# Recurrent mixer on one core: three PSUM copies moved from VectorE to ScalarE, in stages 0, 1 and 3 of the chunked scan

### Which function is being tuned?

```python
def wkv7_scan(r, decay, k, v, kk, a, reverse):
    def step(s, inp):
        r_t, w_t, k_t, v_t, kk_t, a_t = inp
        s = (s * w_t[:, :, None, :]
             - jnp.einsum('bhij,bhj->bhi', s, kk_t)[..., None] * (kk_t * a_t)[:, :, None, :]
             + v_t[..., None] * k_t[:, :, None, :])
        return s, jnp.einsum('bhij,bhj->bhi', s, r_t)
    ...
def rwkv7_mixer(p, lp):
    ...
    w_log = -jax.nn.softplus(-(lp['rwkv_w0'] + jnp.einsum('btdr,drc->btdc', jnp.tanh(wd), lp['rwkv_w_up']))) - 0.5
    decay = jnp.exp(-jnp.exp(w_log))
    a = jax.nn.sigmoid(lp['rwkv_a0'] + jnp.einsum('btdr,drc->btdc', ad, lp['rwkv_a_up']))
    ...
```

### Which lines change?

In stages 0 and 1 the third output of each group (the transposed blocks, `btok_Mrb` part 0 and `ktok`) is copied from PSUM by ScalarE, which first waits for VectorE's work on the same stage and group. In stage 3 the copy into `M2X` goes to ScalarE too, ahead of its two others, and VectorE has nothing left in that stage. TensorE's `batch` follows the two lists of stages, so its stages 1 and 2 now wait for ScalarE as well, and its stage 4 for ScalarE alone. The calls of the sigmoids keep their places in the program.

```diff
-        ACT_STAGES = (3, 4, 5, 7, 8, 10)
-        VECTOR_STAGES = (0, 1, 2, 3, 4, 5, 6, 7, 9, 10)
+        ACT_STAGES = (0, 1, 3, 4, 5, 7, 8, 10)
+        VECTOR_STAGES = (0, 1, 2, 4, 5, 6, 7, 9, 10)
...
                 sa.wait_ge(*rp.at(*k, s, g))
-                if s == 3:
+                if s in (0, 1):
+                    sa.wait_ge(*rv.at(*k, s, g))
+                    m = sa.copy(inner((btok_Mrb[:, h, 0, :], ktok[:, h, :])[s]), quad(o, 192, 128))
+                elif s == 3:
+                    sa.copy(M2X[:, h, 0, :], same(o, 0))
                     sa.copy(sq_c[:, h, :], same(o + 1, 0))
...
                 if s == 0:
                     TT(inner(sq_a[:, h, :]), quad(o, 192, 0), mask_in(up[0]), M)
-                    TT(inner(btok_Mrb[:, h, 1, :]), quad(o, 192, 64), mask_in(up[3]), M)
-                    m = ve.tensor_copy(inner(btok_Mrb[:, h, 0, :]), quad(o, 192, 128))
+                    m = TT(inner(btok_Mrb[:, h, 1, :]), quad(o, 192, 64), mask_in(up[3]), M)
                 elif s == 1:
                     TT(inner(Q[:, h, 0, :]), quad(o, 192, 0), mask_in(up[2]), M)
-                    TT(inner(Mrk[:, h, :]), quad(o, 192, 64), mask_in(up[3]), M)
-                    m = ve.tensor_copy(inner(ktok[:, h, :]), quad(o, 192, 128))
+                    m = TT(inner(Mrk[:, h, :]), quad(o, 192, 64), mask_in(up[3]), M)
...
-                elif s == 3:
-                    m = ve.tensor_copy(M2X[:, h, 0, :], same(o, 0))
```

### What does the profiler show before the change?

One profiled execution on the slowest core, in us unless ns is written; L12 is line 12 of the kernel. 1 busy time (PEld: TensorE's weight loads), 2 busy tenths in 40 slices (PEclk: granted clock), 3 DMA queues, 4 the chain that ended last, 5 costly groups with the idle time before them and its releaser, 6 DMA issues.

```text
span 3530.2 us, 60872 instructions
## 1 busy us (share of the span) xinstructions
PE 3404.7 (96%) x26620; PEld 3214.3 (91%) x26620; DVE 1794.4 (51%) x3152; ACT 981.0 (28%) x1607; POOL 50.7 (1%) x62
## 2 busy tenths in 40 slices
PE   7999999999997999999999999999999879999998
PEld 7999999888776999999999999998887669999998
DVE  5443445664877443333454434456558774333334
ACT  4221223222453321221331212232134633221222
POOL 0000000000000000000000000000000000000000
PEclk9999999999999999999999999999999989999999
DMA  3222121331051212112122221222300512122121
GB/s 138 62 71 76 58 68 62 102 105 63 16 186 48 90 53 80 58 59 73 60 76 73 68 77 54 77 97 68 112 35 21 210 54 66 60 71 62 53 71 62
DMA packets 78456, 264.30 MB, mean 75 GB/s; under 512 B 8738, under 2 KB 8738, under 8 KB 76912
## 3 DMA queue, kind: packets, MB, share of 16 engines
q1 hardware_dynamic: 74640, 248.08, 21.3%
q0 software_dynamic: 3552, 12.34, 1.1%
HBM read 230.50 MB, written 29.88 MB: 74 GB/s over the span
## 4 chain that ended last, share of the span: by engine, by line
PE 91%; DVE 7%; issue 1%; ACT 1%; DMA 0%; SPq 0%; DVEq 0%
PE ps L769 90%; DVE uv L2228 1%; PE ps L1287 1%; DVE rstd L1781 0%; DVE sc L2281 0%; DMA x<-xT 0%; DVE M2X L2010 0%; DVE xab L2217 0%; DVE xab L2218 0%; DVE Mrk L1997 0%; DVE sc L2292 0%; DVE yab L2231 0%; DVE hout L2382 0%; DVE ktok L1998 0%; DVE sums L2235 0%
## 5 line engine op out<-in xcount | busy, mean ns | idle before, releaser
L769 PE MATMUL ps<-hh,wh 128*128 128x384 f32 (+2 forms) x3520 | 1188.1, 338 | 11.4 <-DVE hl L1789 10.3
L769 PE MATMUL ps<-hl,wh 128*128 128x384 f32 (+2 forms) x3520 | 1179.1, 335 | 0.0
L769 PE MATMUL ps<-hh,wl 128*128 128x384 f32 (+2 forms) x3520 | 1178.6, 335 | 0.0
L769 PEld LDWEIGHTS ps<-hh,wh 128*128 128x128 f32 x3520 | 663.2, 188 | 35.6 <-issue 15.9
L769 PEld LDWEIGHTS ps<-hl,wh 128*128 128x128 f32 x3520 | 663.3, 188 | 15.3 <-issue 0.3
L769 PEld LDWEIGHTS ps<-hh,wl 128*128 128x128 f32 x3520 | 663.0, 188 | 14.1
L1415 ACT CAST wh<-wring 128x1024 fp32r<-128x1024 f32 (+2 forms) x372 | 346.2, 955 | 660.8 <-PE ps L769 654.8
L769 PE MATMUL ps<-act_high,wl 128*128 128x384 f32 x1408 | 470.3, 334 | 0.0
L769 PE MATMUL ps<-act_high,wh 128*128 128x384 f32 x1408 | 470.3, 334 | 0.0
L769 PE MATMUL ps<-act_low,wh 128*128 128x384 f32 x1408 | 470.3, 334 | 0.0
L1895 DVE TENSOR_TENSOR silu<-ps,rstd 128x384 f32<-128x384 f32 x176 | 97.9, 556 | 700.2 <-PE ps L769 700.2
(11 more groups left out here) (266 smaller groups left out, 3312.5 us busy)
## 6 DMA issues: line engine op xcount, KB each, us to landing
wring<-wa SPq DMA_DIRECT2D x244, 512.0 KB, 3.6
wring<-wa SPq DMA_DIRECT2D x64, 384.0 KB, 3.1
wring<-wa SPq DMA_DIRECT2D x64, 320.0 KB, 3.0
bias<-bias SPq DMA_DIRECT2D x24, 512.0 KB, 6.3
conv_q_k<-stage SPq DMA_DIRECT2D x28, 384.0 KB, 2.6
kern_rows<-kst POOLq DMA_DIRECT2D x12, 512.0 KB, 3.2
outT<-x SPq DMA_DIRECT2D x2, 3072.0 KB, 10.5
kern<-kern_rows SPq DMA_DIRECT2D x12, 512.0 KB, 7.3
```

The costliest lines, as they stand in the source:

```text
L769: return pe.matmul(out, lhsT, rhs, start=start, stop=stop)
```

### How fast was the old version?

| | before |
|---|---|
| median of 3 runs | 3532.58 us |
| profiled execution | 3532.03 us |
| its span | 3530.2 us |
| TensorE matmul busy | 3404.7 us (96%) |
| VectorE busy | 1794.4 us (51%) |
| ScalarE busy | 981.0 us (28%) |
| granted TensorE clock, mean | 0.99 |
| chain that ended last | TensorE 91%, VectorE 7%, issue 1%, ScalarE 1% |

### Did it help?

Change in run time: +1.1%.

The changed kernel took 3572.93 us (median of 4 runs, 3567.09 to 3577.29), the kernel before 3533.68 us (4 runs) beside it: ratio 1.0109, 95% interval 1.0097 to 1.012, some 39 us slower. The profiled execution took 3577.29 us with a span of 3575.5 us.

The account below looks back on a forecast made before the run. TensorE sets the pace, with short waits for VectorE. Six passes at 3.9 us make 23 us; the third pass may hide some and the fourth gain up to 1 us per layer, leaving about 20: 3553 us, range 3543 to 3560.

Parts of the forecast that it names:

- Sigmoid 0 behind the copies makes product 1 start 2.8 us later in the second pass: Stage 1, second pass: sigmoid 0 ends about 890.2, so product 1 starts near 890.3 instead of 887.52, 2.8 us later.
- Stage 3 starts 3.9 us later, which makes about 20 us in all: Second pass: stage 3 starts about 896.9 instead of 892.98; six passes at 3.9 us give 23 us, about 20 left.
- the third pass hide some of the delay: Third pass of each layer: TensorE already waits for the state steps, which may hide some delay; no separate size given.
- From there everything depends on what came before, so I see nothing that gives it back: From the start of stage 3 on: the 3.9 us delay stays; sigmoid 2 meets no copies and sigmoid 3 had slack.
- The gain from the lighter VectorE, up to 1 us in a pass: Fourth pass: up to 1 us gained per layer; rival: about 1 us in each of eight passes, 3525 us, faster 0.05.
- The copy of stage 3 buys nothing: Stage 3: taking its copy off VectorE was claimed to buy nothing visible, size zero.

### Why was the prediction right in direction and missed the size?

The forecast was 3553 us in a range of 3543 to 3560; the kernel took 3572.93 us. It foresaw slower, and by the right first cause, but with half of the loss.

**Main cause.** ScalarE works through its program in order, and in six of the eight passes its sigmoids 0 and 1 now stand behind three copies each that wait for VectorE. TensorE makes small products 0 to 3 between its groups, product 1 waits for sigmoid 0 and product 2 for sigmoid 1, and during or soon after these waits its granted clock falls to half. The waits cost about 18 us over the six passes and the clock about 22 us: with products of no use in the waits, the sigmoid as late as ever but the clock at 1.00, the kernel took 3551.34 us, against 3572.93 us without them and 3533.25 us for the kernel before.

**Sigmoid 0 behind the copies makes product 1 start 2.8 us later in the second pass: right.** It started 2.77 us later, counted from product 0 (5.93 us against 3.16 us). That the order of ScalarE's program does it, and not the copying, was shown from both sides. With the copies kept but these two sigmoids moved ahead of the copies of groups 1 and 2, the kernel took 3531.23 us, level with before. With no copy moved and only a wait for VectorE's last group put ahead of the two sigmoids it took 3573.98 us.

**Stage 3 starts 3.9 us later, which makes about 20 us in all: right at full clock, a little large.** With the clock kept up by the products of no use it was 3.4 us: from product 0 to stage 3 12.00 us (900.84 - 888.84) against 8.62 us before (892.98 - 884.36). From product 0 of one pass to that of the next 3.1 us were left. The forecast let the third pass hide some of the delay. Up to product 3 it hid none: 15.81 us from product 0 (946.21 - 930.40) against 12.14 us before (934.93 - 922.79). All six passes came to 18.1 us.

**"From there everything depends on what came before, so I see nothing that gives it back": the step that failed.** Little was given back, but something was added that the sum had no term for. It priced everything behind the delay with durations from rows at the granted clock 1.00, and with the idle time that the sum itself foresaw that clock was lost. In the second pass TensorE ran for 16 us at 0.50 right after the wait of 2.70 us, and product 1 took 2.07 us in place of 1.12. The Trainium skill, "TensorE: Matmul & The Clock Gate", in its part on the HAM clock gate, says that the throttled state is the default and that activity releases it, at 1.2 and 2.4 GHz. The granted clocks of 0.50 and 1.00 here agree with the two levels; the release came late, as TensorE was busy for 9.38 of 9.40 us at 0.50 before the clock rose. The term that the sum lacked was 21.6 us (3572.93 - 3551.34), as large as the one that was counted.

**The gain from the lighter VectorE, up to 1 us in a pass: not seen.** With all three copies off VectorE and the two sigmoids ahead of the copies of groups 1 and 2, TensorE's wait for VectorE ahead of stage 3 (4.6 us in eight places before) is gone, yet the ratio is 0.9995 (0.9986 to 1.0004). In the second pass TensorE waits 0.49 us for sigmoid 0 instead, and stage 3 starts within 0.12 us of where it did.

**The copy of stage 3 buys nothing: right.** Moved alone it gave 3532.97 us, ratio 0.9998 (0.9988 to 1.0007), so it costs nothing either.

### What carries over to other kernels?

Before work is moved to an engine that is 28% busy, look at what stands behind it in that engine's program: here two sigmoids of 0.69 us in each of six passes stood behind the moved copies, and the next TensorE product hung on each. When a sum foresees that TensorE will stand idle in a place where it had been kept busy, price the time after the idle stretch at the lower clock too, as a second case, and look at granted clock by stage, not at its mean (0.99 before and 0.981 after). Moved copies and the place of what follows them are to be tried together: with the sigmoids a few instructions earlier the same move cost nothing, though it gained nothing either.

### What did the runs show of the hardware?

- A wait of 2.70 us of TensorE in the changed kernel's second pass, after 10 us in which it was busy for 9.66, was followed by 16 us at the granted clock 0.50, in the last 9.4 us of which TensorE was busy for 9.38. Four products of no use (1.96 us) in the first wait of a pass and two more (1.10 us) in the second kept the clock at 1.00 in all six passes.
- The same wait does not always bring the same fall. With no copy moved and only the sigmoids held back, a wait of 2.95 us in the second pass left product 1 at 1.12 us, and the clock fell after the next wait, of 1.89 us. From product 0 of the first pass to that of the second the changed kernel took 45.00 us (891.63 - 846.63) where the one before took 38.08 (884.36 - 846.28), and from the second to the third 48.95 (940.58 - 891.63) against 38.43 (922.79 - 884.36): 6.9 and 10.5 us lost, with waits for sigmoid 0 of 2.70 us in both. The four runs of the changed kernel also scatter more, 3567.09 to 3577.29 us, than the four with the clock kept up, 3550.20 to 3554.27 us. What decides when the clock falls and how long it stays low was not tried.
- The table load was not made ahead of time: with the wait added ahead of the sigmoid it started at 897.11, when VectorE's work let the sigmoid go, although ScalarE had been idle for 3.14 us. Its 1.28 us lay whole in TensorE's wait, which ended at 899.14. Whether a load placed ahead of the copies would have shortened that wait was not tried.
